# Three modulations moved into the MLP: one behind the up projection of column blocks 2, 4 and 6

**Trace summary.** How to read it: one execution, slowest core, us unless ns; L and a number is a source line. 1 busy time by engine, 2 the same in 40 slices (tenths; PEclk the granted TensorE clock), 3 DMA queues, 4 the chain that set the end, 5 groups by cost and what they waited for, 6 DMA issues and landing times.

```text
span 1202.1 us, 14742 instructions
## 1 busy us (share of the span) xinstructions
PE 1009.4 (84%) x6042; PEld 821.6 (68%) x6042; DVE 551.8 (46%) x845; ACT 431.1 (36%) x694; POOL 202.4 (17%) x242
## 2 busy tenths in 40 slices
PE   3998758999997839877999788798895988898986
PEld 3886647989985629535788656567674868676865
DVE  3655433444445452215536544535445133655653
ACT  4445332443443454315531132321326135212442
POOL 3500023100101140120010101002214000740001
PEclk8999977999998869988999989999886888999988
DMA  8632155555556122123014434123323131123040
GB/s 302 218 115 92 33 196 177 181 198 182 186 199 227 62 77 71 40 70 105 1 37 158 140 106 141 39 102 105 106 71 107 53 105 57 35 66 125 1 140 35
DMA packets 83782, 134.09 MB, mean 112 GB/s; under 512 B 4841, under 2 KB 42651, under 8 KB 83460
## 3 DMA queue, kind: packets, MB, share of 16 engines
q1 hardware_dynamic: 79520, 120.54, 30.6%
q0 software_dynamic: 3184, 8.08, 2.0%
q10 hardware_dynamic: 1012, 4.53, 1.1%
HBM read 132.04 MB, written 1.10 MB: 111 GB/s over the span
## 4 chain that ended last, share of the span: by engine, by line
PE 70%; DVE 10%; ACT 8%; issue 5%; POOL 4%; DMA 4%; ACTq 0%; POOLq 0%; DVEq 0%
PE banks L508 28%; PE banks L672 8%; PE banks L770 8%; PE banks L789 7%; PE banks L659 4%; PE banks L551 4%; PE banks L640 3%; ACT w_hi L1121 3%; DVE w_lo L1590 3%; PE banks L647 2%; PE banks L612 1%; DMA wraw<-in_l_w_mod 1%; PE banks L585 1%; POOL arena L2420 1%; DVE arena L1999 1%
## 5 line engine op out<-in xcount | busy, mean ns | idle before, releaser
L1590 DVE TENSOR_TENSOR w_lo<-wraw,w_hi 128x2048 fp32r<-128x2048 f32 (+3 forms) x73 | 167.8, 2300 | 251.2 <-ACT w_hi L1121 251.2
L1121 ACT CAST w_hi<-wraw 128x2048 fp32r<-128x2048 f32 (+3 forms) x73 | 135.5, 1858 | 210.3 <-PE banks L508 123.2
L508 PE MATMUL banks<-w_hi,uT_hi 128*128 128x512 f32 (+2 forms) x400 | 160.4, 401 | 10.3 <-DVE w_lo L1590 5.8
L508 PE MATMUL banks<-w_lo,uT_hi 128*128 128x512 f32 (+2 forms) x400 | 156.5, 391 | 0.0
L508 PE MATMUL banks<-w_hi,uT_lo 128*128 128x512 f32 (+2 forms) x400 | 156.3, 391 | 0.0
L508 PE MATMUL banks<-uT_hi,w_hi 128*128 128x256 f32 (+1 forms) x264 | 95.6, 362 | 22.6 <-DVE arena L2152 7.0
L508 PEld LDWEIGHTS banks<-w_hi,uT_hi 128*128 128x128 f32 x400 | 78.7, 197 | 25.7 <-issue 12.4
L508 PE MATMUL banks<-uT_lo,w_hi 128*128 128x256 f32 (+1 forms) x264 | 91.6, 347 | 0.0
L508 PE MATMUL banks<-uT_hi,w_lo 128*128 128x256 f32 (+1 forms) x264 | 91.4, 346 | 0.0
L508 PEld LDWEIGHTS banks<-w_hi,uT_lo 128*128 128x128 f32 x400 | 78.4, 196 | 14.8
L508 PEld LDWEIGHTS banks<-w_lo,uT_hi 128*128 128x128 f32 x400 | 79.0, 197 | 13.2
(11 more groups left out here) (257 smaller groups left out, 1950.6 us busy)
## 6 DMA issues: line engine op xcount, KB each, us to landing
wraw<-in_l_w_in SPq DMA_DIRECT2D x26, 1024.0 KB, 5.2
wraw<-in_l_w_mod SPq DMA_DIRECT2D x21, 1024.0 KB, 5.2
wraw<-in_w_up SPq DMA_DIRECT2D x11, 1024.0 KB, 5.3
wraw<-in_w_down SPq DMA_DIRECT2D x11, 1024.0 KB, 5.0
wraw<-in_l_w_out SPq DMA_DIRECT2D x8, 1024.0 KB, 5.0
wraw<-in_w_in SPq DMA_DIRECT2D x6, 1024.0 KB, 7.6
H<-in_w_up SPq DMA_DIRECT2D x5, 1024.0 KB, 5.3
H<-in_w_down SPq DMA_DIRECT2D x5, 1024.0 KB, 5.1
```

Of the source, the lines that this page charges most:

```text
L508: m = t.matmul(u.ps[:, 0:n], l[x], r[y], start=(kc + k + j == 0), stop=(kc == kparts - 1 and k == kn - 1 and j == 2))
L1121: a.copy(K.halves(name)[0], K.raw(name)).then_inc(K.sem("weights_hi"), 1)
L1590: v.tensor_tensor(lo, K.raw(name), hi.bitcast(F32), ALU.subtract).then_inc(K.sem("weights_lo"), 1)
```

**Timings so far.**

- time, median of 3 runs: 1201.92 us (1201.71 to 1204.1)
- the profiled execution: time, span: 1203.38 us, 1202.1 us
- PE busy: 1009.4 us (84%), 6042 matmuls
- DVE, ACT, POOL busy: 551.8, 431.1, 202.4 us
- PE busy, granted clock, 160 to 184 us (modulations 0 to 2): 9.43 of 24 us, 0.62
- PE busy, granted clock, 215 to 374 us (inside the MLP): 158.17 of 159 us, 1.00
- DMA share of its 16 engines, 215 to 374 us: 0.57 at 186 GB/s

**Reference program.**

```python
# first block, after the output projection (w_o) and its residual
v_ = rmsnorm(h, g_pre_mlp)
a  = relu(v_ @ w_up)                       # w_up: 1024 x 4096
ff = (a * a) @ w_down                      # w_down: 4096 x 1024
h  = h + rmsnorm(ff, g_post_mlp)
gate = sigmoid(h @ w_ple_gate + b_ple_gate)
h  = h + rmsnorm(gate * (p @ w_ple_proj), g_post_ple)
# second block, for each of its two layers
w_mod, b_mod = mods[layer]                 # w_mod: 1024 x 3072
shift_l, scale_l, gate_l = split(silu(c) @ w_mod + b_mod, 3)
shift_c, scale_c, gate_c = split(silu(c_ctx) @ w_mod + b_mod, 3)
u_lat = rmsnorm_2(h_lat, norms[layer]) * (1 + scale_l) + shift_l
```

**Patch.** Modulations 1, 2 and 3 are taken from their places and put behind the up projection of column blocks 2, 4 and 6, ahead of the down projection of blocks 1, 3 and 5, in the order of the loads and in the programs of all engines. Inside the MLP they take their PSUM bank from the MLP's ring. The three landing buffers and the rule by which chunks get them are as they were.

```diff
+MLP_MODS = {2: 1, 4: 2, 6: 3}
@@ _chunks (order of the loads)
     mods(0, 1)
     for c in range(8):
         fm(f"up{c}", "w_up", c * 512, c * 512 + 512)
-        if c == 0:
-            mods(1, 2)
+        if c in MLP_MODS:
+            mods(MLP_MODS[c], 1)
         if c:
             for h in range(2):
                 one(f"down{c - 1}.{h}", "w_down", 4 * c - 4, 4 * c, h * 512, h * 512 + 512)
...
     tm("pg0", "w_ple_gate", 0, 512)
-    mods(3, 1)
     tm("pg1", "w_ple_gate", 512, 1024)
@@ _use_order
-    ahead = {1: "up0.0", 2: "up0.0", 3: "ple", 5: "mq.1", 6: "mk.1", ...
+    ahead = {5: "mq.1", 6: "mk.1", ...
@@ Kit
-        self.mod_ring, self.up_ring = Ring(2, 6, 3, 6, 3, 6, 3, 6, 6, 6, 6, 3), Ring(4, 5, 6, 7)
+        self.mod_ring, self.up_ring = Ring(2, 3, 6, 3, 6, 6, 6, 6, 3), Ring(4, 5, 6, 7)
-def te_mods(K, m):
+def te_mods(K, m, ring=None):
-    u = te_bank(K, K.mod_ring.next(), ("mod", m))
+    u = te_bank(K, (ring or K.mod_ring).next(), ("mod", m))
@@ te_first_mix
-    for m in (0, 1, 2):
-        te_mods(K, m)
+    te_mods(K, 0)
     te_norm_turn(K, "mlp", 2, D)
@@ te_mlp, behind the two chunks of up{c}
+        if c in MLP_MODS:
+            te_mods(K, MLP_MODS[c], K.up_ring)
         if c:
             sl = (c - 1) % 2
...
-    te_mods(K, 3)
@@ ac_mlp, ve_mlp at the same place
+        if c in MLP_MODS:
+            ac_mods(K, MLP_MODS[c])        # ve_mods in ve_mlp
@@ ve_first_mix
-    for m in range(3):
-        ve_mods(K, m)
+    ve_mods(K, 0)
@@ ve_ple
-    ve_mods(K, 3)
@@ po_first_block
-    for m in range(3):
-        po_mods(K, m)
+    po_mods(K, 0)
     for n in range(16):
         rl = K.relu[:, n % 4, :]
         g.wait_ge(*K.taken_out(("up", n // 2, n % 2)))
         g.tensor_tensor(rl, rl, rl, ALU.mult).then_inc(K.sem("relu_squared"), 1)
+        if n % 2 and n // 2 in MLP_MODS:
+            po_mods(K, MLP_MODS[n // 2])
...
-    po_mods(K, 3)
```

More of the change, by code:

```diff
@@ L159, in _use_order @@
 def _use_order():
-    ahead = {1: "up0.0", 2: "up0.0", 3: "ple", 5: "mq.1", 6: "mk.1", 7: "mv.1", 8: "z00.0", 9: "z00.0", 10: "mo.0", 11: "z01.1"}
+    ahead = {5: "mq.1", 6: "mk.1", 7: "mv.1", 8: "z00.0", 9: "z00.0", 10: "mo.0", 11: "z01.1"}
     out = []
@@ L1810, in ve_mlp @@
                 v.tensor_tensor(lo, K.relu[:, n % 4, :].rearrange("p (f s) -> p f s", f=2), hi.bitcast(F32), ALU.subtract).then_inc(K.sem("hidden_lo"), 1)
+        if c in MLP_MODS:
+            ve_mods(K, MLP_MODS[c])
         if c:
```

**After the run.** Run time went up by 2.5%.

The changed kernel took 1232.71 us (median of 4 runs, 1230.55 to 1235.75) against 1203.01 us (median of 4) of the kernel before: ratio 1.0247, 95% interval 1.0215 to 1.0278. It is slower by about 30 us. The profiled executions spanned 1229.8 and 1202.1 us, 27.7 apart; stretches are read from profiled executions, so they account for 27.7 of the 30 us.

What follows compares the result with a forecast made beforehand. TensorE alone was taken to bound the MLP, with waits for weights added by the move. 1201.9 - 4.4 (ahead and behind) + 5.6 (matmuls) + 27 (waits) + 1 (clock) = 1231 us, 80% range 1221 to 1241.

Steps and rivals of the forecast that it cites:

- waits for weights: Inside the MLP: TensorE waits 4.2 us before down 1.1 and up 3.0, 0.6 before down 1.0; 9 us a modulation, 27 together.
- the fixed giving out of the buffers: Inside the MLP: the queue keeps its order, so down 1.0, down 1.1 and up 3.0 pass one buffer, 9.65 us a round.
- Added matmuls: Inside the MLP: three modulations added to a full TensorE, 1.88 us each, 5.6 us together.
- The split of the waits: Inside the MLP: per modulation, TensorE's matmuls 1.88 us and, counted separately, 9 us of waiting.
- the term for the clock: Inside the MLP: waits could drop the granted clock for the chunk behind them; 1 us in the sum, some us upward allowed.
- Ahead of the MLP: Before the MLP: activation tiles stand before modulation 2 ends at 184.34 us; 3 to 5 us won, 4 taken.
- Behind the MLP: After the MLP: modulation 3 ends at 385.39 us, but `ple` could not begin before 384.94; 0.4 us won.
- The rival: Inside the MLP: buffers free early, loads stay hidden, 1200 us; chances: faster by over 0.2% 0.04, within 0.2% 0.03.
- warmer start: Start of the MLP, part of the rival: with it, 4.4 to 5.6 us are taken off against 5.6 us added.

**Why the prediction was right.**

The forecast was 1231 us, from five terms; the time was 1232.71 us. The main cause of the longer time is that TensorE's next weights come late: each modulation inside the MLP makes three loads follow each other through one landing buffer, which costs 8.6 us beside 1.9 us of matmuls, three times. In what follows, down 1.0 and down 1.1 are the two chunks of `w_down` for block 1, used right behind modulation 1, and up 3.0 is the first chunk of `w_up` for block 3, used behind them.

**Main cause, waits for weights: forecast 9 us a modulation, measured 8.6.** The argument was that the two chunks of a modulation hold two of the three landing buffers until TensorE multiplies them, so that the next three chunks pass one after the other through the third. The chain of the changed kernel shows these three rounds of load, cast and subtraction through one buffer, 9.3, 9.3 and 9.6 us long; the forecast had taken 9.65 for each. From the end of one down pair to the start of the second up pair behind it the program now takes 32.7 us, where one up pair and one down pair took 22.4. The 10.3 us are the modulation's 1.9 us and 8.4 us of the buffers, and 0.24 us on the up pair behind (11.75 against 11.51) makes 8.6. With two landing buffers of their own for the modulations, and all loads, matmuls and places kept, the kernel took 1206.6 us: 26 of the 30 us were gone. That the buffers and not the DMA's traffic are the cause is shown by the same run: it moved the same bytes, at 202 GB/s where the changed kernel moved 178, and no wait for weights was left inside the MLP.

**A part of it is the fixed giving out of the buffers.** The argument had this too: up 3.0 goes through the same buffer as down 1.1 and waits for its subtraction, although the modulation's two buffers have been free for about 10 us. They had been given to two chunks that stand behind up 3.0 in the queue. With the two buffers handed to down 1.1 and up 3.0 at once the kernel took 1218.7 us, 14 less, of which 9 were won inside the MLP. What was left of the wait there, 2.7 to 3.0 us ahead of down 1.1, is that of the held buffers themselves: its load began when the modulation's first matmuls were done.

**Added matmuls: 1.88 us each, right as a count, not as a separate cost.** TensorE did spend 1.9 us on each. But inside the insertion they do not set the end. With three quarters of these matmuls left out the kernel took 1232.8 us, the same, and its three stretches 32.8, 32.5 and 32.8 us. The sum came out right because it took the waits from the moment at which TensorE would be done with the modulation: matmuls and waits together fill the length of the rounds. Only where the waits are gone (landing buffers of their own) do the matmuls cost their 1.88 us.

**The split of the waits was off, and so was the term for the clock.** The forecast had TensorE idle for 9 us a modulation; it was idle for 5.0 in the first, 16.5 us in all three. The difference is for the most part TensorE's clock: behind the pause of 3.6 us it fell from 1.00 to a mean of 0.59, down 1.1 ran slowly, and the last round ended only shortly behind it. As the rounds set the end, this cost no time. The sum had allowed 1 us for it. The 0.24 us on each up pair behind are something else: those pairs ran at a granted clock of 1.00, and what the 0.24 us are stays open.

**Ahead of the MLP: forecast 4 us won, measured 4.2.** The turn now begins when the activations stand, and the MLP starts at 187.1 us in place of 191.3. A further 0.9 us was won by a clock that rose sooner: the MLP's first 192 matmuls took 24.64 us against 25.58, with a granted clock of 0.87 in the first 12 us against 0.78. The sum had left that out.

**Behind the MLP: forecast 0.4 us won, measured 1.3 us lost.** The pause between the last down matmul and `ple` did shrink as argued, from 12.2 to 11.9 us, since the residual sets its end: VectorE's last input of `ple` stood at 411.35 us and `ple` began at 411.45. But nothing runs on TensorE in it any more, the clock was 0.73 in the next 7.7 us (0.83 before, in 6.9), and `ple` took 7.63 us against 6.76. With modulation 3 alone moved this part grew by 2.2 us. Part of it lies later in the program and varied from kernel to kernel (825.6 to 831.1 us); why, was not tested.

**The closeness of the total is luck in part.** In the profiled pair the difference is -4.2 ahead of the MLP, three times 10.5 for the insertions, -0.9 for the clock at its start and 1.3 behind it, 27.7 us in all; the forecast difference was 29.2. Terms that were too high (the rounds, the 1 us for the clock) and too low (behind the MLP) partly cancel, and the runs of the changed kernel alone lie between 1230.55 and 1235.75 us.

The rival, that the loads would stay hidden and the time end at 1200 us, fell: they were not hidden. Made true by added buffers, it gave 1206.6 us, above the 1200 named: the MLP started 3.4 us earlier than before, but the three modulations cost 2.1 us each. Its warmer start did not come in that run (25.45 us for the first 192 matmuls against 25.58, the clock 0.79 against 0.78), and where it came, in the changed kernel, it gave 0.9 us. Why the clock rose sooner in one than in the other, whose programs up to there are the same but for the landing buffers, no run tells.

**What to carry to other kernels.**

A chunk that is used as it landed holds its buffer until the matmul, while one that is split gives it back early: moving the first kind into a stretch that is bound by TensorE costs the look-ahead of the second. Count, for each chunk behind the moved one, which release its load waits for; if two in a row go through one buffer, the price is load + cast + subtraction against the matmuls of one chunk (here 9.3 us against 5.5), although the DMA's engines are busy for little more than half of the time (0.57 here). An added piece of work is free or costly by the chain, not by its own length: here 1.9 us of matmuls cost 10.5 us with three buffers and 2.1 us with five, and with three buffers removing most of them changed nothing.

**What the runs showed of the hardware that was not expected.**

The length of a pause alone did not tell whether TensorE's clock fell behind it. In the changed kernel the down chunk behind a pause of 3.6 us ran at 0.59 over 7.5 us, and with the modulation's buffers handed over at once the one behind a pause of 3.0 us ran at 0.65 over 8.5 us. But with most of a modulation's matmuls left out, in the second insertion, the down chunk behind a pause of 3.5 us ran at 1.00. It was done early, the pause behind it became 3.9 us in place of 1.5, and there the clock did fall: the up pair took 14.27 us (0.80) in place of 11.75 (1.00). The slow matmuls had moved from a place where the rounds of the one buffer hid them to one where TensorE sets the end, and cost 2.5 us there. This was seen in one of three insertions of one profiled execution; whether the matmuls left out brought it about was not tested.

And the down pair behind a modulation took 11.15 us against 10.91 even with no wait ahead of it and a granted clock of 1.00 over it (landing buffers of their own, 237.6 to 248.8 us); no run tells why.
